# The root of the token norm applied after the products, and the SiLUs moved, in a fused transformer step

### What does this kernel compute?

```python
def rms_norm(x, g):
    y = x * lax.rsqrt(jnp.mean(x * x, axis=-1, keepdims=True) + EPS)
    return y * g

def conv_ffn(h, buf, w_gate, w_up, conv_w, conv_b, w_down):
    T = h.shape[1]
    a = h @ w_gate
    ext = jnp.concatenate([buf, a], axis=1)
    c = conv_b + sum(conv_w[j] * ext[:, j:j + T] for j in range(3))
    y = (jax.nn.silu(c) * (h @ w_up)) @ w_down
    return y, ext[:, -2:]

xp = xp + mixer_out(...)                       # the mix
xp = xp + conv_ffn(rms_norm(xp, norm2_g), ...)[0]
```

### Which lines change?

The token's root is no longer multiplied into the normalised input. The products are made from the unscaled sums, with only the channel factor (norm2_g) applied when they are split; since the root is a factor of a token, it is multiplied onto the gate rows, and onto the SiLU results, which carries it to the up rows. So the token sums T1, T2 and T3 are made during the last piece of the mix, and the roots are only needed in the first group's later part. C22 is no longer copied by ScalarE into a buffer (pu): VectorE reads its bank. VectorE also takes the last gate quadrant from its bank (with the root), instead of ScalarE. The first tap of the convolution moves from VectorE to ScalarE. The first SiLU stands after the copies of item 0 of the up rows and not before, the second one after those of item 3; VectorE's second convolution stands after the up rows' C11. The third weight sum overwrites a raw weight, and buffers are laid out anew.

The core of the diff:

```diff
 def matrix(m, g, b, first):   # TensorE's waits
+                    if i == 0 and first:
+                        pe.wait_ge(ln_ready, 2)
                     if i == 6:
-                        pe.wait_ge(u3_ready, m * 2 + (z + 1))
+                        pe.wait_ge(c22_ready, m * 2 + (z + 1))
...
                 def copies(m, g, b, i, first, last):
-                        elif i == 4:
-                            if not first:
-                                act.wait_ge(c22_ready, m)
-                            a(pu[:, z, :], src, ACT.Copy).then_inc(u3_ready, 1)
-                        elif i == 6 and b == 0:
-                            if not first:
-                                act.wait_ge(cv_ready, g * 2)
-                            a(gate[1][:, 2 + z * ZW:2 + (z + 1) * ZW], src, ACT.Copy).then_inc(c21g_ready, 1)
...
+                def newest_tap(g, c, first):
+                    w = keep["vec"][:, bass.ds(g * G2 + (VECTORS["conv_w"][0] + 2 * FC + c), 1)]
+                    bias = keep["vec"][:, bass.ds(g * G2 + (VECTORS["conv_b"][0] + c), 1)]
+                    if c:
+                        act.wait_ge(c21g_ready, g * 2 + 2)
+                    if not first:
+                        act.wait_ge(c21u_ready, g * 2)
+                    a(conv[:, c, :], gate[c][:, 2:2 + TT], ACT.Identity, bias=bias, scale=w).then_inc(cf_ready, 1)
...
                 def gate_matrix(m, g, first):
+                    if first:
+                        for i in range(11, 16):
+                            x_high(i)
                     copies(m, g, 0, 0, first, False)
...
-                    sample_gates(m, g, 0)
-                    copies(m, g, 0, 6, first, False), next_quad(m, g, 0, 6, False)
+                    sample_gates(g, 0), newest_tap(g, 0, first)
+                    next_quad(m, g, 0, 6, False)
 
                 def up_matrix(m, g, first, last):
+                    newest_tap(g, 1, first)
+                    copies(m, g, 1, 0, False, last), next_quad(m, g, 1, 0, last)
+                    next_quad(m, g, 1, 1, last)
                     silu(g, 0)
-                    copies(m, g, 1, 0, False, last), next_quad(m, g, 1, 0, last)
-                    silu(g, 1)
-                    next_quad(m, g, 1, 1, last)
                     copies(m, g, 1, 2, False, last), next_quad(m, g, 1, 2, last)
                     copies(m, g, 1, 3, False, last), next_quad(m, g, 1, 3, last)
-                    copies(m, g, 1, 4, False, last), next_quad(m, g, 1, 4, last)
+                    silu(g, 1)
+                    next_quad(m, g, 1, 4, last)
...
+                def make_t2(j):
+                    dve.wait_ge(m_free, 2 * KC + KH + j + 1)
+                    dve.wait_ge(t1_scaled, j + 1)
+                    v.scalar_tensor_tensor(t2f[:, j, :], acc[:, KH + j, right], g2[:, KH + j:KH + j + 1], t1f[:, j, :], ALU.mult, ALU.subtract).then_inc(t2_ready, 1)
...
-                for j in range(KH):
-                    scale(NPC - 1, j, 2 * j), scale(NPC - 1, KH + j, 2 * j + 1)
-                    make_t1(j)
-                    if j:
-                        x_low(8 + j)
-                    make_t2(j)
...
-                    v.tensor_scalar(out, src[:, 2:T + 2], w(2), bias, ALU.mult, ALU.add)
-                    link(v.tensor_scalar(old, few[:, :, 2:2 + TS], w(2), bias, ALU.mult, ALU.add))
...
+                def by_root(g, c):
+                    dve.wait_ge(silu_ready, g * 2 + (c + 1))
+                    v.tensor_tensor(conv[:, c, :], conv[:, c, :], total[:, :], ALU.mult).then_inc(cr_ready, 1)
...
-                    c22(m, gates[1])
+                        dve.wait_ge(rb_ready, NPC)
+                    c22(m, 0, gates[1])
+                    dve.wait_ge(c22_ready, m * 2 + 2)
+                    v.tensor_tensor(gates[1][:, right], gates[1][:, right], total[:, right], ALU.mult).then_inc(gr_ready, 1)
                     c12(m, 0, gates[0])
-                    last_gates(m, g, first)
+                    dve.wait_ge(c12_ready, m * 2 + 2)
+                    v.tensor_tensor(gates[0], gates[0], total[:, :], ALU.mult).then_inc(gr_ready, 1)
+                    for z in range(2):
+                        cols = slice(z * ZW, (z + 1) * ZW)
+                        dve.wait_ge(p_ready, m * UNITS + (12 + z + 1))
+                        v.tensor_tensor(gates[1][:, cols], bank(0, "a", z)[:, 0:ZW], total[:, cols], ALU.mult).then_inc(c21g_ready, 1)
+                    last_gates(g, first)
                     convolve(g, 0, link)
-                    convolve(g, 1, link)
                     if not first:
                         dve.wait_ge(p_stored, g * 16)
-                    c11(m + 1, g, 1, u[:, 0, :])
-                    c22(m + 1, u[:, 1, :])
-                    dve.wait_ge(silu_ready, g * 2 + 2)
-                    dve.wait_ge(c22_ready, m + 2)
+                    c11(m + 1, 1, u[:, 0, :])
+                    convolve(g, 1, link)
+                    by_root(g, 0)
+                    c22(m + 1, 1, u[:, 1, :])
+                    by_root(g, 1)
+                    dve.wait_ge(cr_ready, g * 2 + 2)
+                    dve.wait_ge(c22_ready, m * 2 + 4)
                     v.tensor_tensor(u[:, 1, right], u[:, 1, right], conv[:, 1, right], ALU.mult)
```

More of the change, by code:

```diff
@@ L1891 @@
 S_ORDER = {2: 2, 3: 1, 4: 3, 5: 4}
[L1894 to L1901, removed]
+X_STEPS = [(name, j) for name in ("B11", "B21", "T3", "T2", "T1", "B22", "T4") for j in range(4)]
+X_ITEMS = ("B11", "B21", "T2", "T1", "T3", "B22", "T4")
+X_FIRST = {name: X_STEPS.index((name, 0)) for name in X_ITEMS}
+X_SLOTS = {(1, 1): (0,), (1, 2): (1,), (1, 3): (2,), (1, 4): (3,), (2, 0): (4,), (2, 1): (5,), (2, 2): (6,), (2, 3): (7,),
+           (2, 5): (8,), (2, 6): (9,), (2, 7): (10,)}
+L_SLOTS = {(1, 2): (0,), (1, 3): (1,), (1, 4): (2,), (1, 5): (3,), (2, 1): (4,), (2, 2): (5,), (2, 3): (6,), (2, 4): (7,), (2, 6): (8,), (2, 7): (9,)}
 def y_count(r):
@@ L1939, in tail @@
         OS, total, raw, o_first = keep["OS"], keep["total"], keep["m_raw"], keep["o_first"]
-        sq = [at(f"f_sq{j}", [P, PW], CONV_AT + j * PW)[:, :] for j in range(2)]
+        sq = [at(f"f_sq{j}", [P, PW], -DEAD + j * PW)[:, :] for j in range(2)]
         rs = at("f_rs", [P, 2, H, NS], SMALL_AT)
         araw = [at(f"f_raw{b}", [P, G2, KC, P], RAW_AT + b * G2 * D) for b in range(2)]
-        asum = [at(f"f_sum{s}", [P, KH, P], SUM_AT + s * QW) for s in range(4)]
+        asum = [at(f"f_sum{s}", [P, KH, P], SUM_AT + s * QW) for s in range(3)]
         braw = [at(f"f_braw{s}", [P, KH, P], RAW_AT + s * QW) for s in range(8)]
@@ L1958, in tail @@
         T4 = [late[:, KH:KC, right], late[:, KH:KC, left]]
-        t1f = at("f_t1f", [P, KH, HF], T1_AT + KH * HF)
+        t1f = at("f_t1f", [P, KH, HF], CONV_AT)
         t2f = at("f_t2f", [P, KH, HF], U_AT)
         operands = [B11, B21, T2, T1, T3, B22, T4]
+        g2 = vector(keep, "norm2_g")
+        ng = at("f_ng", [P, KH], -DEAD + 1328)
         pw = at("f_pw", [P, 2, ZW], PW_AT)
-        pv = at("f_pv", [P, 2, ZW], PW_AT + HF)
-        pu = at("f_pu", [P, 2, ZW], PW_AT + 2 * HF)
+        pv = at("f_pv", [P, 2, ZW], PV_AT)
         u = at("f_u", [P, G2, TT], U_AT)
@@ L1973, in tail @@
         stage = [at(f"f_stage{s}", [P, PW], B11_AT + 2 * PW * FC + s * PW) for s in range(STAGES)]
-        ybuf = [at(f"f_y{s}", [P, 4 * P], PW_AT + 4 * P * s) for s in range(YBUFS)]
+        ybuf = [at(f"f_y{s}", [P, 4 * P], PV_AT + 4 * P * s) for s in range(YBUFS)]
         gp = [ps(f"f_gp{n}", [P, 512]) for n in range(NPC)]
@@ L2012, in tail @@
         ms_ready, ln_ready, rb_ready = sem("f_ms_ready"), sem("f_ln_ready"), sem("f_rb_ready")
-        res_stored = [sem(f"res_stored{n}") for n in range(NPC)]
+        res_stored = [sem(f"res_stored{n}") for n in range(NPC + 1)]
         clear_last(nc, keep)
-        nrm_ready, tf_ready = sem("nrm_ready"), sem("tf_ready")
+        t1_ready, t1_scaled, t2_ready, t3_ready, t4_ready = sem("t1_ready"), sem("t1_scaled"), sem("t2_ready"), sem("t3_ready"), sem("t4_ready")
         xh_ready, xl_ready = sem("xh_ready"), sem("xl_ready")
@@ L2063, in keep_residual @@
                     sp.wait_ge(m_free, n * KC + end)
-                    sp.dma_start(io["x_d"][:, first:end, piece(n)], acc[:, first:end, piece(n)]).then_inc(res_stored[n], 16)
+                    s = n if n < NPC - 1 else n + first // KH
+                    sp.dma_start(io["x_d"][:, first:end, piece(n)], acc[:, first:end, piece(n)]).then_inc(res_stored[s], 16)
                 def weights(g, b):
@@ L2090, in residual_back @@
                 def residual_back(n):
-                    sp.wait_ge(res_stored[n], 16 * (KC if n == NPC - 1 else 1))
+                    for s in ((n,) if n < NPC - 1 else (n, n + 1)):
+                        sp.wait_ge(res_stored[s], 16 * (KH if n == NPC - 1 else 1))
                     sp.dma_start(acc[:, :, piece(n)], io["x_d"][:, :, piece(n)]).then_inc(r_in[n], 16)
@@ L2197, in sums @@
```

(150 more changed lines are left out.)

54 lines of the change are left out of this document (24 added, 30 removed).

### What does the profiler show before the change?

How to read it: one execution, slowest core, us unless ns; L and a number is a source line. 1 busy time by engine, 2 the same in 40 slices (tenths; PEclk the granted TensorE clock), 3 DMA queues, 4 the chain that set the end, 5 groups by cost and what they waited for, 6 DMA issues and landing times.

```text
span 1540.7 us, 26920 instructions
## 1 busy us (share of the span) xinstructions
PE 1448.3 (94%) x10118; PEld 1368.9 (89%) x10118; DVE 836.0 (54%) x1433; ACT 709.4 (46%) x1422; POOL 612.3 (40%) x452
## 2 busy tenths in 40 slices
PE   6999999999999998999769999999999999999998
PEld 5988988898989887699769999999999999999998
DVE  6558545764675477674793555454445546523400
ACT  6536445645654564462444333434433344534432
POOL 0000300120021003130556766667676657666663
PEclk9999989998999999999979999999999999999999
DMA  8211003101300215464311221222122138766642
GB/s 280 84 56 42 28 17 97 42 28 46 95 15 28 71 43 164 143 188 146 98 28 58 84 62 49 83 83 81 59 83 73 38 129 281 254 186 209 216 155 66
DMA packets 160498, 153.67 MB, mean 100 GB/s; under 512 B 7959, under 2 KB 132508, under 8 KB 160412
## 3 DMA queue, kind: packets, MB, share of 16 engines
q1 hardware_dynamic: 159454, 152.24, 31.9%
q10 hardware_dynamic: 958, 0.26, 0.1%
HBM read 116.73 MB, written 35.74 MB: 99 GB/s over the span
## 4 chain that ended last, share of the span: by engine, by line
PE 42%; DVE 8%; issue 6%; ACT 1%; DVEq 0%; ACTq 0%; POOL 0%
PE f_up L2236 7%; PE f_up L2237 7%; PE f_up L2238 7%; PE f_gp L2238 5%; PE f_gp L2236 5%; PE f_gp L2237 5%; PE f_dn L2236 1%; PE f_dn L2238 1%; PE f_dn L2237 1%; DVE f_conv L2790 1%; DVE f_conv L2793 1%; DVE f_conv L2795 1%; DVE f_conv L2791 1%; DVE room L2672 0%; DVE f_conv L2792 0%
## 5 line engine op out<-in xcount | busy, mean ns | idle before, releaser
L2217 POOL TENSOR_TENSOR f_qlo<-f_braw,f_qhi 128x512 fp32r<-128x512 f32 x132 | 173.5, 1319 | 96.6 <-ACT f_qhi L2500 96.6
L143 PE MATMUL z_ps<-h_hi,w_hi 128*128 128x352 f32 x600 | 205.3, 342 | 0.0
L145 PE MATMUL z_ps<-h_hi,w_lo 128*128 128x352 f32 x600 | 197.2, 329 | 0.0
L144 PE MATMUL z_ps<-h_lo,w_hi 128*128 128x352 f32 x600 | 196.7, 328 | 0.0
L2213 POOL TENSOR_TENSOR f_qlo<-f_sum,f_qhi 128x512 fp32r<-128x512 f32 x88 | 131.8, 1505 | 84.7 <-ACT f_qhi L2475 84.6
L578 POOL TENSOR_TENSOR room<-room 128x1056 f32<-128x1056 f32 x4 | 9.7, 2433 | 330.1 <-ACT room L1235 330.1
L2500 ACT ACTIVATE f_qhi<-f_braw 128x512 fp32r<-128x512 f32 x132 | 83.2, 630 | 125.0 <-PE f_gp L2238 64.7
L2213 POOL TENSOR_TENSOR f_qlo<-f_raw,f_qhi 128x512 fp32r<-128x512 f32 x66 | 87.4, 1332 | 87.6 <-ACT f_qhi L2475 87.6
L143 PEld LDWEIGHTS z_ps<-h_hi,w_hi 128*128 128x128 f32 x600 | 116.6, 194 | 1.8 <-issue 1.3
L144 PEld LDWEIGHTS z_ps<-h_lo,w_hi 128*128 128x128 f32 x600 | 117.1, 195 | 0.3
L145 PEld LDWEIGHTS z_ps<-h_hi,w_lo 128*128 128x128 f32 x600 | 116.0, 193 | 0.0
(11 more groups left out here) (449 smaller groups left out, 4774.4 us busy)
## 6 DMA issues: line engine op xcount, KB each, us to landing
f_braw<-w_down SPq DMA_DIRECT2D x132, 256.0 KB, 3.6
w_raw<-w_in SPq DMA_DIRECT2D x28, 512.0 KB, 4.1
a_d<-f_u SPq DMA_DIRECT2D x11, 1056.0 KB, 7.1
f_stage<-a_d SPq DMA_DIRECT2D x66, 176.0 KB, 3.5
f_raw<-w_gate SPq DMA_DIRECT2D x22, 512.0 KB, 5.0
f_raw<-w_up SPq DMA_DIRECT2D x22, 512.0 KB, 5.2
room<-x_d SPq DMA_DIRECT2D x6, 1408.0 KB, 7.9
room<-x_prompt SPq DMA_DIRECT2D x8, 512.0 KB, 7.2
```

Of the source, the lines that this page charges most:

```text
L143: nc.tensor.matmul(out, whi[:, k, :], hi[:, k, :], start=(k == 0), stop=False)
L144: nc.tensor.matmul(out, whi[:, k, :], lo[:, k, :], start=False, stop=False)
L145: last = nc.tensor.matmul(out, wlo[:, k, :], hi[:, k, :], start=False, stop=(k == chunks - 1))
L2217: tt(qlo[q % ITEMS][:, :, :], braw[q % 8][:, :, :], qhi[q % ITEMS][:, :, :].bitcast(F32), ALU.subtract).then_inc(aw_ready, 1)
```

### How long did it take before?

| | |
|---|---|
| median of three runs | 1534.78 us |
| profiled execution, its own time | 1542.69 us |
| its span | 1540.7 us |
| TensorE matmul busy | 1448.3 us, 94% |
| VectorE busy | 836.0 us, 54% |
| ScalarE busy | 709.4 us, 46% |
| GpSimd busy | 612.3 us, 40% |
| granted TensorE clock, mean | 0.973 |

### What happened to the run time?

New time over old: 0.9738, so faster.

The changed kernel took 1499.31 us (median of four runs, 1489.31 to 1500.01) beside 1537.29 us of the kernel before on the same chip: a ratio of 0.9738, interval 0.9679 to 0.9797, so about 40 us less.

The account below looks back on a forecast made before the run. TensorE was taken to bound the feed-forward, its waits being what counts. From 1534.8 us, 28 for the loop's waits and 20 for the first group were subtracted, giving about 1487 us, range 1474 to 1507.

Parts of the forecast that it names:

- both waits of the loop: Loop groups: TensorE's waits for the pw copy and the up rows' pv copy both go, 14.5 + 13.1, about 28 us.
- the shorter way to the SiLU: Loop: the way to both SiLUs is shorter by a tap, named with the copy order for the same 28 us.
- VectorE has room for the root multiplies: VectorE: its gaps, 8.81 us idle before one add, can hold the added multiplies and bank reads, against two taps removed.
- The edge called tightest: Up rows: item 6 now waits for C22 behind the second convolution and one root multiply; counted just in time.
- the way to a slower time: Loop: VectorE reaches the up rows' C22 some 4 us late per group, giving 1545 us; slower by over 1% 0.02.
- the first group would give back 20 us: First group: about 20 of 29 us lost to TensorE idle time and lower clock come back.
- VectorE's series behind the last root: First group: with token sums made during the mix, this long series leaves the path; about 20 us come back.
- what would remain at 9 us: First group: short waits for last sum of squares, T2 splits, last logarithm and late first C22, some 9 us with clock.

### Why was the prediction right in sign and range, and where its terms were off?

The measured 1499.31 us lies inside the range of 1474 to 1507 us and 12 us above the 1487 us forecast.

**The main cause is the order on ScalarE and VectorE, not the root factors.** Before, ScalarE did each SiLU of the gate rows ahead of copies of the up rows' partial results (to the buffers pw and pv). The SiLU waits for a convolution on VectorE, and TensorE may not go on accumulating in a bank until the copy is taken; so in each group of the loop TensorE waited twice. With only the SiLUs put behind the copies, and the second convolution behind the up rows' C11, the kernel before took 1504.18 us, 0.9767 of its time; the whole change took 0.9738. Nine groups took 402.86 us before, 370.57 with the whole change and 370.58 with the order alone; in both of the latter TensorE is shown busy without a gap. With everything but the order, the ratio was 0.9943 and the nine groups took 398.77 us.

**That both waits of the loop would go: right.** The prediction counted 28 us for them from the list of waits (14.5 and 13.1 us); they were worth 32.3 us. This term was too small because the list counts only the time in which no matmul is shown, while matmuls overlap. TensorE's timeline in one group before:

```profile
905.62 0.28 PE L2237 MATMUL f_up<-f_t1l,f_qhi 128*128 128x264 f32 x1
905.74 0.28 PE L2238 MATMUL f_up<-f_t1h,f_qlo 128*128 128x264 f32 x1
907.46 0.36 PE L2236 MATMUL f_up<-f_t,f_qhi 128*128 128x264 f32 x1 [1.44 <-ACT f_pv L2524]
907.66 0.29 PE L2237 MATMUL f_up<-f_t,f_qhi 128*128 128x264 f32 x1
```

Undisturbed, a matmul starts every 0.12 us (first two lines). Here two starts take 1.92 us instead of 0.24: 1.68 us lost, where the list says 1.44. Two such waits in a group make most of the 0.5 us by which the group's gain (44.76 to 41.17 us) exceeds its listed waits (27.6 us over nine groups, 3.07 in each). The nine groups as a whole say the same: TensorE's idle time fell from 27.7 us to none, and the same 3052 matmuls were shown busy for 4.6 us less (375.17 to 370.57), both at a granted clock of 1.00.

**That the shorter way to the SiLU helped to remove the waits: not needed.** The prediction named the order and the tap that moved to ScalarE together. The order alone is enough; everything else together, the moved tap among it, leaves 20.1 us of listed waits for the pw copy and 3.7 for the pv copy.

**That VectorE has room for the root multiplies: right.** VectorE is busy 42 us longer, and no wait of TensorE in the loop is put down to it. Not all of the 42 us is added work: with the order alone and no instruction added, VectorE was already busy 24 us longer (859.7 against 836.0). The edge called tightest, VectorE's add of C22 of the up rows ahead of the seventh product (item 6), held: there is no row for it. So the way to a slower time that the prediction named, 1545 us, didn't come about.

**That the first group would give back 20 us: too much by 8.** The prediction counted 29 us lost there (TensorE's idle time, and matmuls at a lower clock), put it down to VectorE's series behind the last root, and set what would remain at 9 us with its clock. The group gave back 11.7 (77.65 to 65.94 us). Two things were off.

First, not all of the loss lay on that path. The 6.6 us of idle time between 800 and 820 us were a wait for the pw copy, which stood behind the first SiLU here too. TensorE's and ScalarE's timelines of the kernel before:

```profile
809.55 0.56 PE L2236 MATMUL f_up<-f_t2h,f_qhi 128*128 128x264 f32 x1 [6.58 <-ACT f_pw L2520]
...
808.04 1.08 ACT L2566 ACTIVATE f_conv<-f_conv 128x1056 f32<-128x1056 f32 x1 [8.64 <-DVE f_conv L2795]
809.03 0.65 ACT L2520 ACTIVATE f_pw<-f_up 128x264 f32<-128x264 f32 x2
```

With the order alone the first group took 73.8 us, 3.9 less than before; with everything but the order it took 69.1, 8.5 less. So the token sums did leave the path behind the last root, but that part of the change was worth nearer to 8 us than to 20.

Second, what remained was sized too small. In the changed kernel TensorE was idle 12.1 us in the first group (listed waits: 4.5 for the last sum of squares, 4.5 for the first C22, 2.9 for the split of T2, 0.2 for that of B22). Its 382 matmuls there were shown busy for 53.8 us, where at 167 in 20 us they would take 45.7: 8.1 more, at a mean granted clock of 0.87. That is 20 us and not 9. Before, by the same count over the whole first group, it was 22.0 and 9.9: the idle time nearly halved, and the clock gave back only 1.9 us.

One reason is the time of VectorE's operations there. Two-input operations on 528 columns took 1.65 to 1.80 us while GpSimd split and summed weights beside them. With GpSimd's work cut to 8 columns of 128 there, they took 0.71 to 0.77 us, the waits for the sum of squares and for the split of T2 were gone, and the first group took 58.8 us, 7.2 less. That is most of the shortfall of 8 us, the clock's part included. The wait for the first C22 stayed at 4.5 us in that run. In the changed kernel VectorE itself takes C22 from the bank, and this add (788.08 us) stands behind its work on B22 (a quadrant of the input) and T4, which starts at 777.41 us; that was read from the trace and not tried.

The Trainium skill, page "SBUF — State Buffer", section "Who interferes with whom", says that a VectorE instruction with two inputs in SBUF contends with a GpSimd instruction that reads SBUF. These traces agree: 1.80 beside 0.71 us for the same operation, and 0.51 us in both kernels for an add with one input in PSUM.

**The end.** The part behind the loop grew by 1.6 us (306.22 to 307.84), which the prediction had at nothing. TensorE's listed wait at the first product of the down projection grew from 1.0 to 2.5 us there. With the order alone the part took 306.2 us and the wait stayed at 1.0, so the growth came with the rest of the change; from what in it wasn't tried.

**The sum.** Parts of the two traces give -11.7 - 32.3 + 1.6 = -42.4 us; the forecast was -48, the ratio of the timed runs says -40. The loop gave 4.3 us more than its term and the first group 8.3 less; that these partly cancel was luck.

### What carries over to other kernels?

When a buffer or bank is handed back by a copy, look at what stands ahead of that copy on its engine, and at what that waits for. Moving a waiting operation behind the copy can be worth more than taking work off: here the order alone gave 36 of about 40 us and no operation was removed. When work moves into a stretch where VectorE and GpSimd both run, take VectorE's durations from rows with GpSimd busy, not from quiet ones.

### What did the runs show that was not expected?

- The last group of the kernel before waited for neither copy, although its order was the old one. VectorE's timeline there, against the group ahead of it (first operation of the first convolution, last of the second):

```profile
1203.93 1.62 DVE L2790 TENSOR_SCALAR f_conv<-bias_room,vec 128x1024 f32<-128x1024 f32 x1
...
1218.58 0.24 DVE L2795 SCALAR_TENSOR_TENSOR f_conv<-f_gsm,vec,f_conv 128x32 f32<-128x32 f32 x1
...
1248.66 1.68 DVE L2790 TENSOR_SCALAR f_conv<-bias_room,vec 128x1024 f32<-128x1024 f32 x1
...
1259.13 0.24 DVE L2795 SCALAR_TENSOR_TENSOR f_conv<-f_gsm,vec,f_conv 128x32 f32<-128x32 f32 x1
```

  The two convolutions took 14.9 us and then 10.7 us. In the last group no sums of a next weight matrix run on GpSimd meanwhile. This suggests that GpSimd's work beside VectorE fed the old waits too; that was read from the trace and not tried by itself.
- GpSimd's operations became longer too: its 154 splits of the gate and up weights, of one shape (128x512), took 1.73 us in the mean in the changed kernel and 1.42 in the kernel before. With the order alone they took 1.54.
- In the changed kernel ScalarE loads a function table four times in a row for the first two roots (1.28 us each, from 743.13 to 749.97 us), because logarithm and exponential alternate. The square that the sum needs stood behind them; VectorE was idle 1.71 us for it. What this costs the first group wasn't tried.
